# A gated linear recurrence on one core: the decay exponents from a running sum of log f on VectorE instead of TensorE's products with a 0/1 table

## The chip, the core and the metric

The kernel runs as one program on one core of a Trainium2 chip. The metric is its device time in microseconds, the median of several executions. The core's engines run side by side, each strictly in the order of its own instructions: TensorE (PE; its weight loads are shown as PEld), VectorE (DVE), ScalarE (ACT), GpSimd (POOL) and SyncE (SP), which starts transfers. They wait for each other through semaphores.

## What is computed

One layer of a streaming encoder for 1024 prompt frames and 32 sample frames of 1024 channels: a condition step, a token mixer, and a two-stage mixture of experts. The change is in one of the mixer's two kinds of heads, the gated recurrence. Cut to what matters:

```python
def hgrn2_chunk(S, q, k, v, logf):
    b = jnp.cumsum(logf, axis=1)                       # running sum over the frames of a chunk
    inter = jnp.einsum('blhk,bhkv->blhv', q * jnp.exp(b), S)
    diff = b[:, :, None] - b[:, None, :]
    dec = jnp.exp(jnp.where(causal[None, :, :, None, None], diff, -jnp.inf))
    A = jnp.einsum('blhk,bmhk,blmhk->bhlm', q, k, dec)
    intra = jnp.einsum('bhlm,bmhv->blhv', A, v)
    bl = b[:, -1]
    k_dec = k * jnp.exp(bl[:, None] - b)
    S_new = jnp.exp(bl)[..., None] * S + jnp.einsum('blhk,blhv->bhkv', k_dec, v)
    return S_new, intra + inter
```

There are four such heads and four retention heads, whose decay is a constant; each has 128 channels. Both end in a norm per head and a gate.

## The kernel before

The program goes through five phases: condition, mixers, output, experts, combine. The mixers (`phase_mixers`) run in four rounds (`R`), one for each pair of a retention head and a gated head. A round has two parts.

In the first, TensorE makes four of the round's eight projections transposed, in 12 pieces of 352 frames (`turned_piece`), among them the forget gate (whose log is `log_f`, channels on the partitions and frames along the row), the key `hk` and the query `hq`. In the second it goes over NT = 9 tiles of frames: tile 0 is the 32 sample frames, tiles 1 to 8 are 128 prompt frames each. The four other projections of tile i are `project(i, 0)` and `project(i, 1)`, twelve products of 512 columns each.

The products of q and k under a decay are split into seven levels, with halves of 64, 32, 16, 8, 4, 2 and 1 frames (`LEVELS`). At each level the exponent of a frame is the size of the sum of log f between it and the frame at the middle of its pair of halves. With the two others (from the frame to the tile's end, and from its start to the frame) a tile has nine rows of exponents for 128 frames. They are made so: `turn_log(i)` turns the tile's `log_f` over on TensorE, ScalarE's `log_high(i)` and VectorE's `log_low(i)` split it into a high and a low part, and `exponents(i)` multiplies both with `steps`, a table of 0 and 1 with 9 x 128 columns, into three places of PSUM, one of which is a projection's bank. ScalarE's `decays(i)` takes exp of them into `decay`. VectorE multiplies these with q and k (`queries(i)`, `keys(i)`).

Each engine's order in a round is written out by hand as a loop over i, in which stages of different tiles stand beside each other. VectorE's turn i is: `state(i - 2)`, `scored(i - 1)` (which begins with `qd_t`, L1184), `gated(i - 2)`, `queries(i)`, `keys(i)`, `log_low(i + 1)`, `rotary(i)` (which ends with `rot`, L1220). ScalarE's turn i is: `squares_of(i - 2)`, `decays(i)`, `normalise(i - 2)`, `copies(i - 1)` (`turned`, L791), `wide_levels(i - 1)`, `log_high(i + 1)`, `values(i)`, `decayed_keys(i)` (`k_dec`, L823), and a store's start. TensorE's turn i is: `exponents(i)`, `project(i, 0)`, in turns 2 and 5 `condition` (64 small products of 1.96 us together, L1026), `scores(i - 1)` (three transposes, L964 and L965, and the level products, L973 to L985), `turn_out(i - 2)` (L1036), `retention_scores(i - 1)` (L992), `project(i, 1)`, `mix(i - 1)` (L1006 to L1016). Behind the last tiles the first three pieces of the next round stand between them (`next_piece`).

Three waits close these orders into a ring, all in the code before and after: ScalarE's `k_dec` of tile i waits for VectorE's `rot` of tile i (L821), `copies(i)` stands behind it in ScalarE's order, and VectorE's `qd_t` of tile i waits for `copies(i)` (L1182).

## Time and profile before

| | |
|---|---|
| time before, median of 3 runs | 1232.65 us (1231.58 to 1233.64) |
| span of the profiled execution | 1229.3 us; 3.35 us less than the median, which also holds what lies around the first and last instruction |
| granted TensorE clock, mean | 0.946 of full speed |
| busy: PE, PEld, DVE, ACT, POOL | 1092.9, 896.2, 708.3, 601.9, 106.0 us |
| mixer rounds' stretch, 105.6 to 630 us: PE, DVE, ACT busy | 504.45, 254.40, 238.78 of 524.4 us |
| the four rounds' tiles | the first `qd_t` of a tile of 128 frames stands at 127.92, 269.79, 411.49 and 553.24 us |

A page's busy time counts an engine's instructions from start to end. Consecutive ones overlap by a little, so that what one costs its engine is the distance from its start to the next one's start. An idle time stands in brackets behind the instruction that ended it, with the one whose end released it.

### The profile page before, as it was taken

What the parts mean: (1) busy time and instruction counts of PE and PEld (TensorE: products, weight loads), DVE (VectorE), ACT (ScalarE), POOL (GpSimd) and SP (SyncE); (2) the same over time, 40 slices, a digit from 0 to 9 for tenths busy, and PEclk for the clock granted to TensorE, in tenths of its full rate; (3) what the DMA queues carried; (4) which work ended last, traced back from release to release, by engine and by line L of the source; (5) the groups of instructions that cost most, each with busy time, mean ns of one, the idle gap of its engine ahead of it and who ended that gap; (6) DMA issues with size and microseconds to landing.
All of it is one profiled execution on the core that took longest, in us unless ns stands there. A gap on an engine that the chain in (4) does not pass through costs nothing. (4 is left out here: it accounts for less than half of the span.)

```text
span 1229.3 us, 26353 instructions
## 1 busy us (share of the span) xinstructions
PE 1092.9 (89%) x8820; PEld 896.2 (73%) x8821; DVE 708.3 (58%) x1321; ACT 601.9 (49%) x1226; POOL 106.0 (9%) x237
## 2 busy tenths in 40 slices
PE   4689999999999999999949999549999998999936
PEld 4588788977898778977837878337887776778722
DVE  4623555245632565326645675777996774767538
ACT  5534445334553444534453222156886674767433
POOL 0000000000000000000000011120011001100150
PEclk9799999999999999999969999659999999999968
DMA  8532222141221321223227341469999996989465
GB/s 334 200 92 74 80 83 60 36 140 53 68 70 55 97 79 35 65 74 118 82 64 218 103 155 60 139 201 337 392 393 359 310 332 218 367 314 353 187 245 206
DMA packets 202399, 210.53 MB, mean 171 GB/s; under 512 B 15612, under 2 KB 169076, under 8 KB 202036
## 3 DMA queue, kind: packets, MB, share of 16 engines
q1 hardware_dynamic: 183120, 177.25, 43.3%
q0 software_dynamic: 5712, 18.23, 4.1%
q10 hardware_dynamic: 13492, 13.96, 3.2%
q8 instruction: 58, 0.95, 0.3%
q14 instruction: 17, 0.14, 0.0%
HBM read 185.32 MB, written 24.08 MB: 170 GB/s over the span
## 5 line engine op out<-in xcount | busy, mean ns | idle before, releaser
L2007 DVE TENSOR_TENSOR experts_w_lo<-all_raw_more,experts_w_hi 128x2048 fp32r<-128x2048 f32 x48 | 108.3, 2287 | 7.2 <-ACT experts_w_hi L1888 7.2
L2007 DVE TENSOR_TENSOR experts_w_lo<-all_raw,experts_w_hi 128x2048 fp32r<-128x2048 f32 x48 | 109.5, 2284 | 4.9 <-ACT experts_w_hi L1888 4.9
L910 PE MATMUL early_ps_proj<-mixers_w_hi,early_h_hi 128*128 128x512 f32 x256 | 106.4, 416 | 2.5 <-ACT mixers_decay L743 2.5
L2175 PE MATMUL experts_ps_g<-experts_w_hi,experts_x_hi 128*128 128x512 f32 x256 | 104.8, 409 | 2.3 <-DVE experts_x_lo L2013 2.3
L912 PE MATMUL early_ps_proj<-mixers_w_hi,early_h_lo 128*128 128x512 f32 x256 | 101.3, 396 | 0.0
L2177 PE MATMUL experts_ps_g<-experts_w_hi,experts_x_lo 128*128 128x512 f32 x256 | 101.1, 395 | 0.0
L2176 PE MATMUL experts_ps_g<-experts_w_lo,experts_x_hi 128*128 128x512 f32 x256 | 100.9, 394 | 0.0
L911 PE MATMUL early_ps_proj<-mixers_w_lo,early_h_hi 128*128 128x512 f32 x256 | 100.7, 394 | 0.0
L1184 DVE TENSOR_TENSOR mixers_qd_t<-mixers_turned,early_tables 128x128 f32<-128x128 f32 (+1 forms) x36 | 10.1, 281 | 152.6 <-ACT mixers_turned L791 135.3
L1888 ACT ACTIVATE experts_w_hi<-all_raw 128x2048 fp32r<-128x2048 f32 x48 | 91.5, 1910 | 3.0 <-DMA all_raw<-in_W_up_e_dram 2.1
L1888 ACT ACTIVATE experts_w_hi<-all_raw_more 128x2048 fp32r<-128x2048 f32 x48 | 91.6, 1912 | 1.3 <-DMA all_raw_more<-in_W_up_e_dram 0.7
L1082 DVE TENSOR_TENSOR mixers_w_lo<-all_raw,mixers_w_hi 128x1024 fp32r<-128x1024 f32 x24 | 28.6, 1221 | 74.3 <-ACT mixers_w_hi L693 74.3
L2175 PEld LDWEIGHTS experts_ps_g<-experts_w_hi,experts_x_hi 128*128 128x128 f32 x256 | 48.8, 190 | 14.8 <-issue 4.7
L910 PEld LDWEIGHTS early_ps_proj<-mixers_w_hi,early_h_hi 128*128 128x128 f32 x256 | 48.3, 189 | 14.1 <-issue 3.2
L1513 PE MATMUL output_ps_o<-output_w_lo,output_o_hi 128*128 128x512 f32 (+1 forms) x144 | 58.0, 403 | 0.0
L1512 PE MATMUL output_ps_o<-output_w_hi_in_more,output_o_hi 128*128 128x512 f32 (+1 forms) x108 | 45.7, 423 | 12.5 <-DVE output_o_lo L1543 12.5
L2177 PEld LDWEIGHTS experts_ps_g<-experts_w_hi,experts_x_lo 128*128 128x128 f32 x256 | 48.6, 190 | 10.8
L912 PEld LDWEIGHTS early_ps_proj<-mixers_w_hi,early_h_lo 128*128 128x128 f32 x256 | 48.1, 188 | 11.2
L2176 PEld LDWEIGHTS experts_ps_g<-experts_w_lo,experts_x_hi 128*128 128x128 f32 x256 | 48.8, 191 | 9.1
L911 PEld LDWEIGHTS early_ps_proj<-mixers_w_lo,early_h_hi 128*128 128x128 f32 x256 | 48.5, 190 | 8.6
L2194 PE MATMUL experts_ps_y<-experts_w_hi,experts_h_hi 128*128 128x512 f32 x128 | 52.4, 409 | 0.4 <-DVE experts_h_lo L2041 0.4
L673 POOL TENSOR_TENSOR mixers_norm<-mixers_norm 128x2 f32<-128x2 f32 (+1 forms) x36 | 6.9, 192 | 523.1 <-ACT mixers_mean_sq L774 523.1
(365 smaller groups left out, 2816.9 us busy)
## 6 DMA issues: line engine op xcount, KB each, us to landing
all_raw_more<-in_W_down_e_dram SPq DMA_DIRECT2D x128, 256.0 KB, 6.0
all_raw<-in_W_gate_e_dram SPq DMA_DIRECT2D x96, 256.0 KB, 4.8
all_raw<-in_W_up_e_dram SPq DMA_DIRECT2D x96, 256.0 KB, 5.9
all_raw<-in_W_in_dram SPq DMA_DIRECT2D x32, 512.0 KB, 4.6
all_raw<-in_W_ada_dram SPq DMA_DIRECT2D x32, 512.0 KB, 5.0
condition_w_ada_in<-in_W_ada_dram SPq DMA_DIRECT2D x4, 2048.0 KB, 11.9
all_raw_more<-in_W_gate_e_dram SPq DMA_DIRECT2D x32, 256.0 KB, 7.4
all_raw_more<-in_W_up_e_dram SPq DMA_DIRECT2D x32, 256.0 KB, 7.6
```

The lines of the kernel that those rows point to most:

```text
L910: pe.matmul(out, xhi, whi, start=(k == 0), stop=False)
L911: pe.matmul(out, xhi, wlo, start=False, stop=False)
L912: last = pe.matmul(out, xlo, whi, start=False, stop=(k == KD - 1))
L1082: dve.tensor_tensor(low_of(u), raw[:, u % 4], f32(high_of(u)), ALU.subtract).then_inc(lo_done, 1)
L1512: pe.matmul(out, hi, w_hi[k][:, at], start=(k == 0), stop=False)
L1513: pe.matmul(out, hi, w_lo[:, k, at], start=False, stop=False)
L1888: act.activation(w_hi[:, 2 * p:2 * p + 2], raw_pair[p], ACT.Copy).then_inc(hi_done, 1)
L2007: dve.tensor_tensor(w_lo[:, 2 * p:2 * p + 2], raw_pair[p], f32(w_hi[:, 2 * p:2 * p + 2]), ALU.subtract).then_inc(lo_done, 1)
L2175: pe.matmul(out, x_hi[:, k, :], w_hi[:, c, at], start=(k == 0), stop=False)
L2176: pe.matmul(out, x_hi[:, k, :], w_lo[:, c, at], start=False, stop=False)
L2177: ins = pe.matmul(out, x_lo[:, k, :], w_hi[:, c, at], start=False, stop=(k == KD - 1))
L2194: pe.matmul(ps_y[:, m_, :], h_hi[:, f, :], w_hi[:, 8 + f, at], start=(f == 0), stop=False)
```

## The change

The table `steps`, its load, its copy, `turn_log`, `log_high`, `log_low` and `exponents` are gone. In their place VectorE makes `spans(i)`: a running sum of the tile's `log_f` along the row (`tensor_tensor_scan` with a row of ones), a wait for it, eight subtractions of 128 columns (the tile's last value, and at each level the value at the middle of each pair), a wait for those, and one pass over 896 numbers that clears their sign bit. ScalarE's exp then reads SBUF, in one instruction of 128 and one of 1024 columns, with a factor of -1 for the second. The tile of 32 frames has shorter rows and five levels. TensorE's waits for `exp_done` are gone. No other engine's order changes.

```diff
-LATE = dict(steps=(len(LEVELS) + 2) * P)
-    between = lambda ref: ((m > ref) & (m <= l)) | ((m > l) & (m <= ref))
-    c["steps"] = np.stack([m > l, *(between(l // (2 * h) * (2 * h) + h - 1) for h in LEVELS), m <= l], 1)
...
-        steps = sb("steps", [P, 9, P], F32R)
-        lf_hi = sb("lf_hi", [P, P], F32R)
-        lf_lo = sb("lf_lo", [P, P], F32R)
+        run_f = sb("run_f", [P, P])
+        span = sb("span", [P, 8, P])
...
-            sp.dma_start(decay.rearrange("p c l -> p (c l)"), a["consts"][:, N_KEPT + N_TABLES:])\
-              .then_inc(fetched, 16)
...
-                def log_high(i):
-
-                    w = frames(i)
-                    act.wait_ge(lft_done, n[9] + (i + 1))
-                    act.wait_ge(d_done, n[9] + i)
-                    act.activation(lf_hi[0:w, :], ps_tr[0:w, 3, :], ACT.Copy).then_inc(lfh_done, 1)
...
-                    act.activation(decay[:, 8, 0:w], ps_cum[:, 0:w], ACT.Exp)
-                    act.activation(decay[:, 4:8, 0:w], ps_d[:, :, 0:w], ACT.Exp)
-                    front = ps_p[(i + 1) % 2].rearrange("p (c l) -> p c l", l=P)
-                    for lo, hi in [(0, 4)] if w == P else [(0, 1), (3, 4)]:
-                        last = act.activation(decay[:, lo:hi, 0:w], front[:, lo:hi, 0:w], ACT.Exp)
+                    act.activation(decay[:, 8, 0:w], run_f[:, 0:w], ACT.Exp)
+                    for lo, hi in [(0, 8)] if w == P else [(0, 1), (3, 8)]:
+                        last = act.activation(decay[:, lo:hi, 0:w], span[:, lo:hi, 0:w], ACT.Exp, scale=-1.0)
...
-                            pe.wait_ge(exp_done, n[9] + 1)
...
-                        if k == 7 and i + 1 < NT:
-                            turn_log(i + 1)
...
-                    pe.wait_ge(exp_done, n[9] + min(i + 2, NT))
...
-                    if i == 0 or 1 < i < NT:
-                        exponents(i)
-                    if i == 0:
-                        turn_log(1)
-                    elif i < NT:
+                    if 0 < i < NT:
                         project(i, 0)
-                    if i == 1:
-                        exponents(1)
...
-                def log_low(i):
+                def spans(i):
 
                     w = frames(i)
-                    dve.wait_ge(lfh_done, n[9] + (i + 1))
-                    dve.tensor_tensor(lf_lo[0:w, :], ps_tr[0:w, 3, :], f32(lf_hi[0:w, :]), ALU.subtract)\
-                       .then_inc(lfl_done, 1)
+                    if i == 0:
+                        dve.wait_ge(logf_done, n[1] + 1)
+                    dve.wait_ge(exp_done, n[9] + i)
+                    dve.tensor_tensor_scan(run_f[:, 0:w], s.const("ones", 0, w), log_f[:, at(i):at(i) + w], 0.0,
+                                           ALU.mult, ALU.add).then_inc(sum_done, 1)
+                    dve.wait_ge(sum_done, n[9] + (i + 1))
+                    b = run_f[:, 0:w]
+                    dve.tensor_tensor(span[:, 0, 0:w], b, b[:, w - 1:w].broadcast_to([P, w]), ALU.subtract)
+                    for c, h in enumerate(LEVELS, 1):
+                        if 2 * h > w:
+                            continue
+                        pairs = b.rearrange("p (b l) -> p b l", l=2 * h)
+                        last = dve.tensor_tensor(span[:, c, 0:w].rearrange("p (b l) -> p b l", l=2 * h), pairs,
+                                                 pairs[:, :, h - 1:h].broadcast_to([P, w // (2 * h), 2 * h]), ALU.subtract)
+                    last.then_inc(level_done, 1)
+                    dve.wait_ge(level_done, n[9] + (i + 1))
+                    lo = 1 if w == P else 3
+                    size = span[:, lo:8, 0:w].bitcast(I32)
+                    dve.tensor_scalar(size, size, 0x7FFFFFFF, None, ALU.bitwise_and).then_inc(d_done, 1)
...
                     if i + 1 < NT:
-                        log_low(i + 1)
+                        spans(i + 1)
                     if 0 < i < NT:
                         rotary(i)
```

On VectorE, in turn 2 of a round (names as above; `_hk` is the key, `mixers_qkv` the projections), before:

```order
L1118 TENSOR_TENSOR mixers_q_lv<-mixers_decay,mixers_hq 128x896
L1129 TENSOR_TENSOR mixers_k_lv<-mixers_decay,mixers_hk 128x1024
L1105 REGISTER_ALU
L1106 TENSOR_TENSOR mixers_lf_lo<-mixers_ps_tr,mixers_lf_hi 128x128
L1213 TENSOR_TENSOR mixers_qk_cos<-mixers_qkv,early_tables 128x256
L1213 TENSOR_TENSOR mixers_qk_sin<-mixers_qkv,early_tables 128x256
L1219 TENSOR_TENSOR mixers_rot<-mixers_qk_cos,mixers_qk_sin 128x2x64
L1220 TENSOR_TENSOR mixers_rot<-mixers_qk_cos,mixers_qk_sin 128x2x64
```

and with the change (the scan is printed here under the name of its instruction's kind, SCALAR_TENSOR_TENSOR):

```order
L1075 TENSOR_TENSOR mixers_q_lv<-mixers_decay,mixers_hq 128x896
L1086 TENSOR_TENSOR mixers_k_lv<-mixers_decay,mixers_hk 128x1024
L1049 SCALAR_TENSOR_TENSOR mixers_run_f<-all_consts_sb,mixers_log_f 128x128
L1051 REGISTER_ALU
L1053 TENSOR_TENSOR mixers_span<-mixers_run_f 128x128
L1058 TENSOR_TENSOR mixers_span<-mixers_run_f 128x128 x7
L1064 TENSOR_SCALAR mixers_span<-mixers_span 128x896
L1170 TENSOR_TENSOR mixers_qk_cos<-mixers_qkv,early_tables 128x256
L1170 TENSOR_TENSOR mixers_qk_sin<-mixers_qkv,early_tables 128x256
L1176 TENSOR_TENSOR mixers_rot<-mixers_qk_cos,mixers_qk_sin 128x2x64
L1177 TENSOR_TENSOR mixers_rot<-mixers_qk_cos,mixers_qk_sin 128x2x64
```

One subtraction between `keys` and `rotary` has become ten instructions of arithmetic.

On TensorE, between `mix(4)` and `project(6, 0)`, before:

```order
L1014 MATMUL mixers_ps_o<-mixers_qkv,mixers_a_hg 128x128
L1016 MATMUL mixers_ps_o<-mixers_s_prompt,mixers_q_in 128x128
L952 MATMUL mixers_ps_lv<-mixers_steps,mixers_lf_hi 128x128
L953 MATMUL mixers_ps_lv<-mixers_steps,mixers_lf_lo 128x128
L952 MATMUL early_ps_d<-mixers_steps,mixers_lf_hi 128x512
L953 MATMUL early_ps_d<-mixers_steps,mixers_lf_lo 128x512
L952 MATMUL early_ps_proj<-mixers_steps,mixers_lf_hi 128x512
L953 MATMUL early_ps_proj<-mixers_steps,mixers_lf_lo 128x512
L910 MATMUL early_ps_proj<-mixers_w_hi,early_h_hi 128x512
```

and with the change:

```order
L960 MATMUL mixers_ps_s<-mixers_qkv,mixers_turned 128x128
L964 MATMUL mixers_ps_o<-mixers_qkv,mixers_a_hg 128x128
L966 MATMUL mixers_ps_o<-mixers_s_prompt,mixers_q_in 128x128
L890 MATMUL early_ps_proj<-mixers_w_hi,early_h_hi 128x512
L891 MATMUL early_ps_proj<-mixers_w_lo,early_h_hi 128x512
```

Six products, of 128 and 512 columns, have gone from between the last of `mix` and the first of `project`.

## Rows read from the trace of the kernel before

**Rows 1.** Waits of the mixer rounds: who waited for whom, us in total, times, longest us
```profile
DVE mixers_qd_t L1184 <- ACT mixers_turned L791: 135.3, 32, 6.2
...
PEld mixers_ps_lv L973 <- issue: 10.5, 32, 1.1
```

**Rows 2.** Timeline of VectorE in the second round, tiles 4 to 6: start us, us
```profile
303.33 0.35 DVE L1189 TENSOR_TENSOR mixers_masked<-mixers_ps_lv,early_tables 128x192 f32<-128x192 f32 x1
303.71 0.50 DVE L1195 TENSOR_REDUCE mixers_a_dg<-mixers_masked 128x32 f32<-128x192 f32 x1
...
305.43 0.28 DVE L1117 TENSOR_TENSOR mixers_q_in<-mixers_decay,mixers_hq 128x128 f32<-128x128 f32 x1
305.63 1.08 DVE L1118 TENSOR_TENSOR mixers_q_lv<-mixers_decay,mixers_hq 128x896 f32<-128x896 f32 x1
...
307.77 0.28 DVE L1106 TENSOR_TENSOR mixers_lf_lo<-mixers_ps_tr,mixers_lf_hi 128x128 fp32r<-128x128 f32 x1
...
313.51 0.29 DVE L1184 TENSOR_TENSOR mixers_qd_t<-mixers_turned,early_tables 128x128 f32<-128x128 f32 x1 [3.74 <-ACT mixers_turned L791]
...
319.16 0.28 DVE L1220 TENSOR_TENSOR mixers_rot<-mixers_qk_cos,mixers_qk_sin 128x128 f32<-128x128 f32 x1
...
323.69 0.29 DVE L1184 TENSOR_TENSOR mixers_qd_t<-mixers_turned,early_tables 128x128 f32<-128x128 f32 x1 [3.73 <-ACT mixers_turned L791]
```

**Rows 3.** Timeline of ScalarE in the same place
```profile
309.28 0.40 ACT L823 ACTIVATE mixers_k_dec<-mixers_rot,mixers_kd_col 128x128 f32<-128x128 f32 x1 [1.93 <-DVE mixers_rot L1220]
...
311.13 0.26 ACT L739 ACTIVATE mixers_decay<-mixers_ps_lv 128x128 f32<-128x128 f32 x1
...
312.47 0.62 ACT L782 ACTIVATE mixers_normed<-mixers_ps_o,mixers_norm 128x128 f32<-128x128 f32 x2
312.99 0.49 ACT L791 ACTIVATE mixers_turned<-mixers_ps_tr 128x384 f32<-128x384 f32 x1
```

**Rows 4.** Timeline of VectorE: first instruction after its long wait, tiles 1, 3, 4, 7
```profile
269.79 0.29 DVE L1184 TENSOR_TENSOR mixers_qd_t<-mixers_turned,early_tables 128x128 f32<-128x128 f32 x1 [6.19 <-ACT mixers_turned L791]
...
291.20 0.29 DVE L1184 TENSOR_TENSOR mixers_qd_t<-mixers_turned,early_tables 128x128 f32<-128x128 f32 x1 [4.75 <-ACT mixers_turned L791]
...
303.12 0.29 DVE L1184 TENSOR_TENSOR mixers_qd_t<-mixers_turned,early_tables 128x128 f32<-128x128 f32 x1 [5.46 <-ACT mixers_turned L791]
...
334.54 0.29 DVE L1184 TENSOR_TENSOR mixers_qd_t<-mixers_turned,early_tables 128x128 f32<-128x128 f32 x1 [1.76 <-ACT mixers_turned L791]
```

**Rows 5.** Timeline of TensorE around one tile's exponents
```profile
295.54 0.39 PE L1016 MATMUL mixers_ps_o<-mixers_s_prompt,mixers_q_in 128*128 128x128 f32 x2
295.99 0.33 PE L952 MATMUL mixers_ps_lv<-mixers_steps,mixers_lf_hi 128*128 128x128 f32 x1
...
297.24 0.40 PE L910 MATMUL early_ps_proj<-mixers_w_hi,early_h_hi 128*128 128x512 f32 x1
```

**Rows 6.** Groups of instructions by shape, VectorE, then ScalarE: busy, mean ns
```profile
L1136 DVE TENSOR_SCALAR mixers_hk<-mixers_hk,early_bound 128x1056 f32<-128x1056 f32 x4 | 3.1, 764 | 0.0
...
L1725 DVE TENSOR_TENSOR_SCAN output_first<-all_consts_sb,output_n_of 128x16 f32<-128x16 f32 x1 | 0.3, 256 | 0.0
...
L1731 DVE TENSOR_TENSOR_SCAN output_tiles<-all_consts_sb,output_extra 128x16 f32<-128x16 f32 x1 | 0.2, 192 | 0.0
...
L757 ACT ACTIVATE mixers_log_f<-mixers_log_f 128x1056 f32<-128x1056 f32 x4 | 4.3, 1085 | 0.0
```

**Rows 7.** Busy us by stretch: PE, PEld, DVE, ACT, POOL, granted clock, DMA share, GB/s
```profile
622.00:624.00 2.00, 0.85 (x28) 0.54 (x29) 1.72 (x7) 0.57 (x2) 0.00 (x0) 1.00 0.00 0
...
626.00:628.00 2.00, 0.79 (x4) 0.79 (x4) 0.52 (x2) 1.00 (x3) 0.33 (x2) 0.56 0.03 4
...
730.00:732.00 2.00, 1.87 (x16) 1.77 (x16) 1.69 (x11) 0.00 (x0) 0.00 (x0) 1.00 1.04 353
732.00:734.00 2.00, 0.32 (x1) 0.33 (x2) 1.93 (x4) 0.00 (x0) 0.00 (x0) 0.51 1.14 368
...
738.00:740.00 2.00, 2.00 (x8) 1.57 (x8) 1.86 (x5) 0.71 (x1) 0.00 (x0) 0.78 0.00 0
```

More of the change, by code:

```diff
@@ L73 @@
               k_decay=2 * HEADS, s_decay=2 * HEADS)
-LATE = dict(steps=(len(LEVELS) + 2) * P)
-CONSTS = {**KEPT, **TABLES, **LATE}
+CONSTS = {**KEPT, **TABLES}
 N_KEPT, N_TABLES = sum(KEPT.values()), sum(TABLES.values())
-AT = {name: at for part in (KEPT, TABLES, LATE) for name, at in zip(part, np.cumsum([0, *part.values()]).tolist())}
+AT = {name: at for part in (KEPT, TABLES) for name, at in zip(part, np.cumsum([0, *part.values()]).tolist())}
 def width(i):
@@ L514, in phase_mixers @@
         bank = [ps_p[0], ps_p[1], ps_d.rearrange("p c l -> p (c l)")]
-        wide, ps_cum, ps_a = ps_lv[:, 256:384], ps_lv[:, 384:512], ps_tr[:, 3, :]
+        wide, ps_a = ps_lv[:, 256:384], ps_tr[:, 3, :]
         lv = ps_lv[:, 0:(SMALL + 1) * 32].rearrange("p (s l) -> p s l", l=32)
@@ L524, in phase_mixers @@
         tr_done, qkt_done, qd_done = sem("tr_done"), sem("qkt_done"), sem("qd_done")
-        lft_done, lfh_done, lfl_done, d_done, exp_done = (sem("lft_done"), sem("lfh_done"), sem("lfl_done"),
-                                                          sem("d_done"), sem("exp_done"))
+        sum_done, level_done, d_done, exp_done = (sem("sum_done"), sem("level_done"), sem("d_done"),
+                                                  sem("exp_done"))
         summed = sem("summed")
@@ L540, in phase_mixers @@
                   f_done, logf_done, roped, rot_done, v_done, kdec_done, tr_done, qkt_done, qd_done,
-                  lft_done, lfh_done, lfl_done, d_done, exp_done, summed, ql_done, kl_done, lv_done, ra_done, masked_done,
+                  sum_done, level_done, d_done, exp_done, summed, ql_done, kl_done, lv_done, ra_done, masked_done,
                   ah_done, ahc_done, ar_done, o_done, s_done, ms_done, seed_log, seed_done, norm_step,
@@ L651, in _ @@
             late_stores(R - 1)
-            sp.wait_ge(fetched, 16 * 7)
+            sp.wait_ge(fetched, 16 * 6)
         @block.gpsimd
@@ L716, in read_block @@
                                 act.wait_ge(lv_done, n[9])
+                                act.wait_ge(sum_done, n[9])
                             act.activation(log_f[:, some_frames], src, ACT.Sigmoid)
@@ L757, in _ @@
                 act.activation(log_f[:, :], log_f[:, :], ACT.Ln).then_inc(logf_done, 1)
-                log_high(0)
                 read_block(3)
@@ L846, in _ @@
                         wide_levels(i - 1)
-                    if i + 1 < NT:
-                        log_high(i + 1)
                     if 0 < i < NT:
@@ L925, in project_sample @@
                     last.then_inc(proj_done, 1)
-                def turn_log(i):
-                    w = frames(i)
-                    if i == 0:
-                        pe.wait_ge(logf_done, n[1] + 1)
-                    pe.wait_ge(lfl_done, n[9] + i)
-                    pe.wait_ge(ar_done, n[9] + max(i - 1, 0))
-                    pe.transpose(ps_tr[0:w, 3, :], log_f[:, at(i):at(i) + w], ident).then_inc(lft_done, 1)
-                def exponents(i):
-                    w = frames(i)
-                    pe.wait_ge(lfl_done, n[9] + (i + 1))
-                    pe.wait_ge(exp_done, n[9] + i)
-                    pe.wait_ge(v_done, n[9] + i)
-                    pe.wait_ge(masked_done, n[9] + max(i - 1, 0))
-                    pe.wait_ge(ahc_done, n[8] + max(i - 2, 0))
-                    if i == 0:
-                        pe.wait_ge(t_read, n[12] + 12)
-                        pe.wait_ge(cleared, 2)
-                    front = ps_p[(i + 1) % 2].rearrange("p (c l) -> p c l", l=P)
-                    parts = [(ps_cum[:, 0:w], steps[0:w, 8, 0:w]), (ps_d[:, :, 0:w], steps[0:w, 4:8, 0:w])]
-                    parts += [(front[:, lo:hi, 0:w], steps[0:w, lo:hi, 0:w])
-                              for lo, hi in ([(0, 4)] if w == P else [(0, 1), (3, 4)])]
-                    for out, table in parts:
-                        pe.matmul(out, lf_hi[0:w, :], table, start=True, stop=False)
-                        last = pe.matmul(out, lf_lo[0:w, :], table, start=False, stop=True)
-                    last.then_inc(d_done, 1)
                 def scores(i):
@@ L1045, in _ @@
                 for p in range(3, 12):
-                    if p == 11:
-                        turn_log(0)
                     turned_piece(p // 3, p % 3, n[8] + (p // 3 + 1), (t_read, n[12] + (p - 2)))
@@ L1066, in _ @@
                     if i >= NT:
-                        next_piece(i - NT + 1, (exp_done, n[9] + 9))
+                        next_piece(i - NT + 1, (v_done, n[9] + 9))
                     if i >= 2:
@@ L1084, in _ @@
             split(1, PRIMED)
-            dve.wait_ge(fetched, 16)
-            dve.tensor_copy(steps[:, :, :], decay[:, :, :]).then_inc(cleared, 1)
+            dve.wait_ge(cleared, 1)
             with dve.Fori(0, R) as g:
@@ L1138, in _ @@
                     split(u, n[8])
-                log_low(0)
+                spans(0)
                 def state(i):
```

1 line of the change is left out of this document (removed).

## Prediction, made before the changed kernel ran

> **What bounds the kernel now.** I began with the waits of the mixer rounds, since only these are touched. VectorE stands before `qd_t` for 135.3 us in 32 waits, and what ends each is ScalarE's `turned` [rows 1]. At first sight that is slack of an engine which is busy half of the time, while TensorE is busy for 504 of the stretch's 524 us. The timelines tell another story. Take the tile whose `qd_t` starts at 313.51. VectorE works without a pause until `rot` ends at 319.16 + 0.28 = 319.44; then the next `qd_t` starts at 323.69, behind 3.73 us of idle time [rows 2]. In between ScalarE works through what stands behind its wait for `rot`: one turn earlier it starts `k_dec` at 309.28, then come the store's start and the squares, the three exps from 311.13, `normed` at 312.47 and `turned` at 312.99 [rows 3], whose end at 313.48 releases the `qd_t` of 313.51. So the two engines form a ring: VectorE's leg 5.93 us, ScalarE's leg 319.44 to 323.69 = 4.25 us, together 10.18 us, which is exactly the distance between the two `qd_t`. Neither leg overlaps the other, since `k_dec` waits for `rot` and `qd_t` for `turned`. TensorE has about the same amount of work in a turn and is nearly always busy, but it waits too: 10.5 us in 32 waits before the level products [rows 1], for ScalarE's exps. Only where a turn has an extra load on TensorE is the ring not the bound: before tile 4 (`condition`, 1.96 us) VectorE idles 5.46 us, before tile 1 6.19 us [rows 4], against 3.74 and 3.73 in plain turns [rows 2]. So the surplus over the ring is 1.73 and 2.46 us there. The 4.75 us before tile 3 [rows 4] are ScalarE's own (it starts the sample states' stores in that turn), so they are part of a leg and no cover.
>
> **What the change removes.** On TensorE the six products take from 295.99 to 297.24, 1.25 us a tile, with the wait ahead of them up to 1.45 us from the last of `mix` (295.54, two products of 0.11 us distance each) [rows 5]; the transpose adds about 0.1. That is some 45 us of TensorE's time in 32 tiles. Since TensorE is not in the ring, I count it as nothing; what it is worth if I am wrong is the first rival. On VectorE `log_low` goes: its neighbour of the same shape starts 0.20 us ahead of the next instruction (305.43 to 305.63) though it lasts 0.28 [rows 2]; so 0.20 us less. ScalarE's `log_high` stands behind `turned` and ahead of `k_dec`, in the time in which ScalarE waits for VectorE anyway (1.93 us before `k_dec`, [rows 3]): nothing. The load of the table before the first round: nothing, VectorE has long waits there.
>
> **What it adds on VectorE, between `keys` and `rotary`, thus on the leg.**
> - Eight subtractions of 128 columns: seven at the distance of 0.20 us, the last one whole, 0.28, and 0.03 for the wait on it (`masked` ends at 303.68, the reduction that waits for it starts at 303.71 [rows 2]). Together 1.71 us. The broadcast middle column costs nothing extra, as `q_lv` has one too and its 1.08 us for 896 columns [rows 2] lie on one line with 0.28 for 128: 1.04 ns a column, 0.147 us fixed.
> - The scan of 128 columns. The trace has only two scans of 16 columns, 192 and 256 ns [rows 6]. Lower end: the price of a subtraction, 0.28. Upper end: all that the dearer one has above the fixed 0.147 grows with the columns, 6.8 ns each, 1.02 us. By the cheaper one it is 0.31 (ordinary slope) to 0.51 (all of its excess by column); I take the middle, 0.41, and 0.03 for the wait.
> - The sign pass over 896 numbers, one source, in SBUF. The nearest row is a tensor_scalar of 1056 columns with 764 ns [rows 6], by proportion 0.65 us; if the integer type costs it that rate, it is `q_lv`'s 1.08. I take 0.65, less the 0.08 overlap: 0.57.
>
> Sum 2.72, less 0.20 for `log_low`: 2.52 us a tile (2.39 to 3.56 by the ends). The Trainium skill ("DVE: opcode table, instruction layouts, handler registers and perf-mode slots", section 6) says that the built-in scan program runs at half throughput; at two cycles a column that is an estimate of 0.41 us, and the sum would be the same. The skill ("VectorE: DVE Perf Modes", the tier table) gives a one-source pass over 4-byte data in SBUF double rate and a two-source one single rate; the trace agrees for floats, 764 ns for 1056 columns against 1.08 us for 896, and no row here shows it for a bitwise operation.
>
> **ScalarE's leg.** Before: 128 + 512 + 512 columns from 311.13 to 312.47, 1.34 us with the small gap ahead of `normed`. After: the 128 (0.26), then 1024 columns from SBUF; 1056 such columns take 1085 ns [rows 6], so 1.05 for 1024. Start to end 0.16 + 1.05 to 0.26 + 1.05: 1.21 to 1.31. I count no change (at most 0.1 us either way). The exponents for this exp are ready early, since `spans(i + 1)` stands ahead of `rotary(i)`.
>
> **The sum.** The ring goes from 10.18 to 12.70 us in a plain turn. Before `qd_t` of tile 0 comes `spans(1)`, before that of tile 1 `spans(2)`, and so on; none stands before that of tile 8. `spans(0)` lies in the round's first part, where VectorE waits for weights. `spans(1)`: nothing (0 to 2.5), as TensorE no longer has the exponents of tiles 0 and 1 ahead of the first scores, and ScalarE's exps then come at about the same time as now. `spans(2)`: 2.52 against a surplus of 2.46, nothing. `spans(3)` to `spans(8)`: 6 x 2.52 = 15.1, less the 1.73 before tile 4: 13.4 us a round, 53.6 in four. The tiles now stand 64.75 us apart from the first to the seventh (269.79 to 334.54 [rows 4]); I expect 78.
>
> Then the clock. TensorE will have under 9 us of work in a ring of 12.7, and it lies so that some 5 us of each turn hold little: a pause until `rot`, three transposes, tiny level products, a pause until `turned`. Such stretches exist: at 622 to 624 us TensorE is busy for 0.85 of 2 us, and at 626 to 628 the clock is 0.56; behind the 0.32 us of 732 to 734 it is 0.51 and comes back at 738 to 740 (0.78) [rows 7]. So I expect the lower level (1.2 GHz) in parts of most turns. In turns with `spans` that is hidden: `project(i, 1)` may run at half rate, since VectorE comes to `rotary` only 7.1 us after `qd_t` (5.93 - 1.19 + 2.52 - 0.20). In the turn of tile 7 there is no `spans`, and from there to the next round TensorE is the bound; about 6 us at half rate lose up to 3 there. I take 2 in 8 of 10 rounds: 6.4 us in four.
>
> 53.6 + 6.4 = 60. The profiled execution has a span of 1229.3, so its span would become 1289.3; with the 3.35 us outside, or on the median of 1232.65 directly: **1293 us**.
>
> **The rivals.**
> - *TensorE was the bound and the gain comes through.* For it: 504 of 524 us busy, and almost no wait of PE itself. Then 1.35 us a tile and about 1 in tile 0 come off: 4 x (8 x 1.35 + 1) = 47, 1186 us. It needs VectorE's and ScalarE's legs to take under some 8.8 us together with the ten new instructions, and they take 10.18 without them. It would decide only if a part of ScalarE's leg ran beside VectorE's, which the order on ScalarE excludes. 6 in 100.
> - *The new VectorE work is dearer.* Scan 1.02, sign pass at single rate (+0.43): 1.04 us a tile more, in seven tiles a round: +29, 1322 us. Either alone gives 1305 to 1310. 17 in 100.
> - *The clock makes TensorE the bound.* If it stays at the lower level in all of a turn, TensorE's 8.8 us become some 15 at most (the small products and pauses don't double), over the ring's 12.7 by 2.3: 28 tiles, +64, 1357; in half of the turns 1325. Against it: once project runs twelve products without a pause the clock comes back, as behind 738 us. The skill ("TensorE: Matmul & The Clock Gate", Part 1) says that idle time throttles the array to 1.2 GHz and sustained work releases it; the rows agree with both halves. 7 in 100.
> - *The forecast, with its small terms either way* (no clock loss, scan 0.31: 1283; exp and `spans(1)` at their upper ends: 1306): 69 in 100. 1 in 100 for no change.
>
> **Range and chances.** 1275 to 1322 leaves out the first rival, most of the clock's, and the far end of the dear one. One from no change can be told here at about 0.2%. Faster 0.06, same 0.01, slower 0.93.
>
> **What would show it.** In the changed profile: `qd_t` starts 12.7 us apart, still released by `turned`, with VectorE's idle time before it near 3.7 us in every turn from tile 1 on, the 5.46 gone; the scan near 0.41, the sign pass near 0.65, each subtraction 0.28; TensorE's busy time in the rounds down by about 45 us with new waits for `rot` and for `normed` or `turned`; a clock below 1.00 in the rounds. The prediction is wrong if `qd_t` stands closer than 10 us, if its idle time shrinks as the new work grows, or if the wait before it is ended by TensorE.

## The result, and the profile after

The changed kernel takes 1300.7 us (median of 4 runs, 1296.68 to 1302.65) against 1232.9 (4 runs, 1231.58 to 1233.64): the ratio is 1.0539, 95% interval 1.0513 to 1.0565. It is slower by 68 us, near the forecast of 1293 and inside its range. The profiled execution has a span of 1294.9 us (before 1229.3) and a granted clock of 0.916 (before 0.946).

The waits of the mixer rounds, of the changed kernel from 105 to 700 us, answer to [rows 1]:

```profile
DVE mixers_qd_t L1141 <- ACT mixers_turned L776: 125.8, 32, 6.4
ACT mixers_k_dec L808 <- DVE mixers_rot L1177: 101.9, 36, 4.8
ACT mixers_qkv L797 <- PE early_ps_proj L892: 89.7, 32, 5.8
PE mixers_ps_ot L986 <- ACT mixers_normed L767: 63.2, 24, 4.6
```

VectorE still waits for ScalarE's `turned`, nearly as long in total as before, although it has some 80 us more to do (335.23 us busy in the rounds, 254.40 before). That is how a ring looks: more work on one leg does not eat the waiting time of that leg. What has grown is ScalarE's wait for `rot`, and TensorE now waits 63.2 us for `normed`.

VectorE's timeline of a plain turn of the changed kernel (start, duration, instruction, idle time in brackets) answers to [rows 2]:

```profile
328.09 0.29 DVE L1141 TENSOR_TENSOR mixers_qd_t<-mixers_turned,early_tables 128x128 f32<-128x128 f32 x1 [3.74 <-ACT mixers_turned L776]
...
331.61 1.22 DVE L1086 TENSOR_TENSOR mixers_k_lv<-mixers_decay,mixers_hk 128x1024 f32<-128x1024 f32 x1
332.75 0.42 DVE L1049 TENSOR_TENSOR_SCAN mixers_run_f<-all_consts_sb,mixers_log_f 128x128 f32<-128x128 f32 x1
333.20 0.29 DVE L1053 TENSOR_TENSOR mixers_span<-mixers_run_f 128x128 f32<-128x128 f32 x1
333.41 1.50 DVE L1058 TENSOR_TENSOR mixers_span<-mixers_run_f 128x128 f32<-128x128 f32 x7
334.94 0.63 DVE L1064 TENSOR_SCALAR mixers_span<-mixers_span 128x896 int32<-128x896 int32 x1
335.48 0.42 DVE L1170 TENSOR_TENSOR mixers_qk_cos<-mixers_qkv,early_tables 128x256 f32<-128x256 f32 x1
...
336.48 0.28 DVE L1177 TENSOR_TENSOR mixers_rot<-mixers_qk_cos,mixers_qk_sin 128x128 f32<-128x128 f32 x1
...
341.02 0.29 DVE L1141 TENSOR_TENSOR mixers_qd_t<-mixers_turned,early_tables 128x128 f32<-128x128 f32 x1 [3.74 <-ACT mixers_turned L776]
```

The four lines from 332.75 on, up to the next instruction's start at 335.48, are the change: 2.73 us, less the 0.20 of `log_low`, 2.53. The idle time ahead of `qd_t` is 3.74, as before, and its releaser is the same. (This turn also holds `ada_row`, 0.20 us, and is therefore 12.93; the next one is 12.70.) ScalarE's leg behind `rot`, in its own timeline, answers to [rows 3]:

```profile
336.80 0.40 ACT L808 ACTIVATE mixers_k_dec<-mixers_rot,mixers_kd_col 128x128 f32<-128x128 f32 x1 [4.76 <-DVE mixers_rot L1177]
...
338.65 0.29 ACT L727 ACTIVATE mixers_decay<-mixers_run_f 128x128 f32<-128x128 f32 x1
338.85 1.04 ACT L729 ACTIVATE mixers_decay<-mixers_span 128x1024 f32<-128x1024 f32 x1
339.98 0.62 ACT L767 ACTIVATE mixers_normed<-mixers_ps_o,mixers_norm 128x128 f32<-128x128 f32 x2
340.50 0.49 ACT L776 ACTIVATE mixers_turned<-mixers_ps_tr 128x384 f32<-128x384 f32 x1
```

From 338.65 to 339.98 are 1.33 us for two exps where three took 1.34: the leg is unchanged. The starts of `qd_t`, one by one, give the distances from tile to tile. Second round, us, worked out from the timelines of each kernel:

| tile to tile | 0-1 | 1-2 | 2-3 | 3-4 | 4-5 | 5-6 | 6-7 | 7-8 |
|---|---|---|---|---|---|---|---|---|
| before | 12.43 | 10.20 | 11.21 | 11.92 | 10.39 | 10.18 | 10.85 | 9.99 |
| after | 12.54 | 12.73 | 15.39 | 12.72 | 12.93 | 12.70 | 13.40 | 10.97 |

(15.39 is the odd one: 13.73 in the first and third round, 14.70 in the fourth.) The two windows of 4 us in which TensorE runs at the lower level, busy or half idle, and the one behind them:

```profile
298.00:302.00 4.00, 2.28 (x8) 2.00 (x9) 1.95 (x7) 2.33 (x7) 0.58 (x3) 0.58 0.01 1
302.00:306.00 4.00, 4.00 (x14) 3.19 (x13) 3.97 (x12) 0.18 (x1) 0.00 (x0) 0.56 0.00 0
306.00:310.00 4.00, 4.00 (x26) 3.42 (x24) 2.89 (x10) 0.82 (x2) 0.00 (x0) 1.00 0.12 34
```

Columns: span of time and its length, busy time of PE, PEld, DVE, ACT and POOL with their instructions, granted clock, share and GB/s of DMA. 0.58 and 0.56 are mostly 1.2 GHz, the lower level. TensorE is busy without a pause in the second window and still at that level; in the third it is back at 2.4 GHz.

### The profile page after: what moved, and what is told of

Same layout as the page of the kernel before. It is cut to its first block and busy times, and to the rows that moved or that the text cites. A ratio compares the mean times of both kernels' runs of the same rounds, so it can differ in the third digit from the quotient of the medians.

```text
span 1294.9 us, 25902 instructions
## 1 busy us (share of the span) xinstructions
PE 1080.3 (83%) x8560; PEld 884.9 (68%) x8561; DVE 789.6 (61%) x1636; ACT 593.6 (46%) x1154; POOL 106.3 (8%) x237
## 5 line engine op out<-in xcount | busy, mean ns | idle before, releaser
L890 PE MATMUL early_ps_proj<-mixers_w_hi,early_h_hi 128*128 128x512 f32 x256 | 121.7, 475 | 0.0
L891 PE MATMUL early_ps_proj<-mixers_w_lo,early_h_hi 128*128 128x512 f32 x256 | 114.0, 445 | 0.0
L892 PE MATMUL early_ps_proj<-mixers_w_hi,early_h_lo 128*128 128x512 f32 x256 | 112.3, 439 | 0.0
L986 PE MATMUL mixers_ps_ot<-all_consts_sb,mixers_normed 128*128 128x128 f32 (+1 forms) x72 | 17.2, 327 | 66.7 <-ACT mixers_normed L767 66.7
L892 PEld LDWEIGHTS early_ps_proj<-mixers_w_hi,early_h_lo 128*128 128x128 f32 x256 | 56.3, 220 | 14.5
L890 PEld LDWEIGHTS early_ps_proj<-mixers_w_hi,early_h_hi 128*128 128x128 f32 x256 | 57.0, 223 | 12.7 <-issue 1.6
L891 PEld LDWEIGHTS early_ps_proj<-mixers_w_lo,early_h_hi 128*128 128x128 f32 x256 | 57.0, 223 | 10.8
L808 ACT ACTIVATE mixers_k_dec<-mixers_rot,mixers_kd_col 128x128 f32<-128x128 f32 (+1 forms) x36 | 14.5, 402 | 101.9 <-DVE mixers_rot L1177 101.9
L797 ACT ACTIVATE mixers_qkv<-early_ps_proj 128x512 f32<-128x512 f32 x32 | 19.1, 597 | 89.7 <-PE early_ps_proj L892 89.7
L2133 PEld LDWEIGHTS experts_ps_g<-experts_w_lo,experts_x_hi 128*128 128x128 f32 x256 | 48.6, 190 | 11.2 <-issue 2.2
L986 PEld LDWEIGHTS mixers_ps_ot<-all_consts_sb,mixers_normed 128*128 128x128 f32 (+1 forms) x72 | 8.7, 160 | 69.3 <-issue 68.9
```

Of the source, the lines that this page charges most:

```text
L797: act.activation(qkv[:, b, :], ps_p[b][:, :], ACT.Copy).then_inc(v_done, 1)
L890: pe.matmul(out, xhi, whi, start=(k == 0), stop=False)
L891: pe.matmul(out, xhi, wlo, start=False, stop=False)
L892: last = pe.matmul(out, xlo, whi, start=False, stop=(k == KD - 1))
L986: last = pe.transpose(ps_ot[:, c, 0:w], normed[0:w, c, :], ident[0:w, 0:w])
L2133: pe.matmul(out, x_hi[:, k, :], w_lo[:, c, at], start=False, stop=False)
```

## The experiments

The kernel before ran on the same chips: 1234 us (1233.9 to 1234.2 as the median of each group of runs).

**The VectorE work alone, on the kernel before.** TensorE, ScalarE and every dependence stay; VectorE gets a scan, six subtractions and a sign pass over 640 numbers behind `log_low`. Nobody reads their results.

```diff
                         log_low(i + 1)
+                        spans(i + 1)      # scan, 6 subtractions, sign pass over 640
```

> The kernel before, all of it, with spans-like work added on VectorE between log_low and rotary, whose results nobody reads: the scan, six of the eight subtractions and the sign pass over 640 columns, 2.17 us a tile by the rows of the changed kernel (0.45 + 1.31 + 0.41). TensorE and ScalarE do exactly what they did before. Ring theory (VectorE's leg and ScalarE's leg add up): plain turns 10.18 + 2.17 = 12.35 us, six of them a round less the 1.73 us of surplus before tile 4, 11.3 a round, 45 in all: 1275 to 1285 us. Rival (the loss comes from what changed on TensorE and ScalarE: lower clock, exps from SBUF): VectorE is busy half of the time and hides it, 1233 to 1240 us.

Measured: 1288.45 us (1285.61 to 1292.33), ratio 1.0438 (1.0405 to 1.0470). Plain turns take 12.45 where they took 10.18, which is the 2.27 us of added work, whole, and the idle time has not moved:

```profile
333.17 0.41 DVE L1116 TENSOR_TENSOR_SCAN mixers_run_f<-all_consts_sb,mixers_log_f 128x128 f32<-128x128 f32 x1
333.62 0.29 DVE L1120 TENSOR_TENSOR mixers_span<-mixers_run_f 128x128 f32<-128x128 f32 x1
333.82 1.09 DVE L1125 TENSOR_TENSOR mixers_span<-mixers_run_f 128x128 f32<-128x128 f32 x5
335.02 0.49 DVE L1131 TENSOR_SCALAR mixers_span<-mixers_span 128x640 int32<-128x640 int32 x1
335.43 0.42 DVE L1238 TENSOR_TENSOR mixers_qk_cos<-mixers_qkv,early_tables 128x256 f32<-128x256 f32 x1
...
340.98 0.29 DVE L1209 TENSOR_TENSOR mixers_qd_t<-mixers_turned,early_tables 128x128 f32<-128x128 f32 x1 [3.75 <-ACT mixers_turned L794]
```

So most of the loss needs nothing but VectorE's work on the leg. The time lies 3 us above the range that was expected. The turn of `condition` (tile 3 to 4) is 14.02 and 14.08 us in the first two rounds, 12.54 and 13.18 in the others. In the two long ones TensorE, which still has its exponents there, starts the turn at the lower level (granted clock 0.50 from 157 to 161 and from 314 to 318 us; 0.77 and 0.57 in the others), and VectorE waits 1 us for `log_high`. Tile 7 to 8 grows as well, to 11.09, 11.07 and 10.56 in the first three rounds, nearly as much as in the kernel after: the longer ring brings the lower level with it, without any change on TensorE.

**TensorE's part alone, halved, on the kernel before.** The products with the low part of log f are left out (the exponents are then less exact).

```diff
-                        pe.matmul(out, lf_hi[0:w, :], table, start=True, stop=False)
-                        last = pe.matmul(out, lf_lo[0:w, :], table, start=False, stop=True)
+                        last = pe.matmul(out, lf_hi[0:w, :], table, start=True, stop=True)
```

> The kernel before without the products with the low part of log f (three of six a tile, about 0.6 us on TensorE; the low part is still made, so the exponents are those of the high part alone). Ring theory: plain turns stay at 10.18 us, only turns with a surplus on TensorE gain, 2 to 3 a round by up to 0.6: 5 to 7 us faster, 1226 to 1229. Rival (TensorE is the bound in all turns): 32 x 0.6 = 20 us faster, 1213.

Measured: 1227.08 us (1225.16 to 1229.69), ratio 0.9945 (0.9921 to 0.9969). Plain turns: 10.17 to 10.20, unchanged. Only where TensorE had a surplus over the ring does it gain: tile 0 to 1 falls from 12.43 to 11.87, tile 3 to 4 from 11.92 to 11.35, the way to the next round from 54.55 to 53.97. The first two in four rounds and the third in three come to 6.2 us, of 6.8 by the ratio. So half of the six products is worth about this much in this order. What all six are worth was not measured.

**The clock, on the kernel after.** Ten products of 512 columns into a place that nobody reads, behind the level products of turns 2 to 8.

```diff
                         scores(i - 1)
+                    if 2 <= i < NT:
+                        keep_warm(i)
```

> The changed kernel with ten more products of 512 columns on TensorE in turns 2 to 8, behind the level products and ahead of the wait for normed, into a bank that nobody reads: 2.3 us a turn of extra work, 65 us in all. Ring theory: plain turns stay at 12.71 us, and the granted clock is 1.00 in most of the tiles; what the lower clock costs (tile 1, the turn of tile 7 and the next round's start, 1 to 2 us a round) goes away: 1291 to 1299 us, a gain of 2 to 9. Rival 1 (the clock is a main cause of the loss): a gain of 20 or more. Rival 2 (TensorE is on the path in the changed kernel): up to 65 us slower.

Measured: 1302.59 us (1299.42 to 1305.3), ratio 1.0566 (1.0529 to 1.0602): no gain, a miss. The clock did what it should (1.00 in all windows from 298 to 318 us, where the kernel after shows 0.58 and 0.56), plain turns stayed at 12.73, tile 7 to 8 came back from 10.97 to 9.98, and the way to the next round from 54.98 to 54.47. But tile 1 to 2, next to a turn with `condition`, grew from 12.73 to 14.83, and so in every round. VectorE's timeline of this run, behind the `qd_t` of tile 1, shows why: it has a new wait for TensorE.

```profile
288.20 0.29 DVE L1151 TENSOR_TENSOR mixers_qd_t<-mixers_turned,early_tables 128x128 f32<-128x128 f32 x1 [4.63 <-ACT mixers_turned L776]
291.52 0.29 DVE L1170 TENSOR_TENSOR mixers_a_ret<-mixers_ps_tr,early_tables 128x128 f32<-128x128 f32 x1 [1.89 <-PE mixers_ps_tr L942]
303.03 0.29 DVE L1151 TENSOR_TENSOR mixers_qd_t<-mixers_turned,early_tables 128x128 f32<-128x128 f32 x1 [3.93 <-ACT mixers_turned L776]
```

So the clock costs about 1.0 + 0.5 us in each of the first three rounds (0.7 + 0.5 in the third), and the cure costs 2.1. It costs up to another 1.0 in tile 0 to 1 of some rounds, where these products do not reach (below). That it costs nothing in plain turns is shown: they did not move with the clock at 1.00.

**The ring opened at one place: `rotary` first.** The kernel after with two calls of VectorE exchanged.

```diff
-                    if i + 1 < NT:
-                        spans(i + 1)
                     if 0 < i < NT:
                         rotary(i)
+                    if i + 1 < NT:
+                        spans(i + 1)
```

> The changed kernel with rotary(i) ahead of spans(i + 1) on VectorE: the same instructions, only the order differs. Ring theory: ScalarE's k_dec and squares now run beside the spans, and only its exps wait for them (2.7 us behind rot in place of 1.85): ScalarE's leg 5.2 us, VectorE's leg 5.73, 10.9 us a plain turn in place of 12.71, 1245 to 1258 us. Rival (VectorE's total work per tile, 9.1 us, or its added 2.5 us as such sets the time): no change, 1297 to 1303.

Measured: 1254.17 us (1253.02 to 1255.14), ratio 1.0170 (1.0143 to 1.0197). Now the idle time takes up the work, as VectorE's timeline shows:

```profile
329.51 0.28 DVE L1177 TENSOR_TENSOR mixers_rot<-mixers_qk_cos,mixers_qk_sin 128x128 f32<-128x128 f32 x1
329.71 0.42 DVE L1049 TENSOR_TENSOR_SCAN mixers_run_f<-all_consts_sb,mixers_log_f 128x128 f32<-128x128 f32 x1
...
332.70 0.34 DVE L1112 SCALAR_TENSOR_TENSOR mixers_s_prompt<-mixers_s_prompt,mixers_last_f,mixers_ps_s 128x128 f32<-128x128 f32 x1
334.74 0.29 DVE L1141 TENSOR_TENSOR mixers_qd_t<-mixers_turned,early_tables 128x128 f32<-128x128 f32 x1 [1.70 <-ACT mixers_turned L776]
```

1.70 in place of 3.74. Plain turns take 10.69, and 47 us of the 68 are gone with the same instructions.

**ScalarE's leg shortened too.** `spans` behind `rotary`, and on ScalarE `copies` and `normalise` ahead of `decays`, so that the exps of the next tile no longer stand between `rot` and `turned`.

```diff
-                    if i < NT:
-                        decays(i)
+                    if 1 <= i <= NT:
+                        copies(i - 1)
...
-                    if 1 <= i <= NT:
-                        copies(i - 1)
+                    if i < NT:
+                        decays(i)
```

> The kernel after with rotary(i) ahead of spans(i + 1), and on ScalarE copies(i - 1) and normalise(i - 2) ahead of decays(i). Theory (the ring through k_dec, copies, qd_t sets the turn): in the last run with rotary ahead, a plain turn took 10.7 us with 1.7 to 1.9 us idle ahead of qd_t, of which the two exps on ScalarE (1.34 us) were a part. With them behind the copy the ring falls by up to 1.3 us to 9.3 to 9.5, close to VectorE's own work of about 8.9 us; about 7 turns in 4 rounds by 1.2 us is 34 us: 1218 to 1235 us. Rival (TensorE holds the turn at 10.7, since it was already waiting little): within 5 us of 1254.

Measured: 1211.54 us (1210.15 to 1215.82), ratio 0.9829 (0.9805 to 0.9854), faster than the kernel before and than expected. Some turns take 9.03 with no idle time ahead of `qd_t`. In others the wait is now for TensorE: in tile 3 to 4, the turn of `condition`, 12.06 us long, ScalarE's `turned` waits 2.58 us for TensorE's transposes.

**TensorE's order as well.** `turn_out` behind `project(i, 1)`, and this cut in two halves around `retention_scores`.

```diff
-                    if i >= 2:
-                        turn_out(i - 2)
+                    if 1 <= i < NT:
+                        project(i, 1, 0)
                     if 1 <= i <= NT:
                         retention_scores(i - 1)
                     if 1 <= i < NT:
-                        project(i, 1)
+                        project(i, 1, 1)
+                    if i >= 2:
+                        turn_out(i - 2)
```

> As the run before it, and on TensorE turn_out(i - 2) stands behind project(i, 1), which is cut in two halves around retention_scores(i - 1), so that TensorE does not wait for normed ahead of its projection. Theory: the turn becomes VectorE's own work, 8.9 to 9.2 us, and the time 1200 to 1225 us, below the kernel before. Rival (TensorE did not wait there for anything that counted): the same as the run before it within 3 us; or the later turn_out delays the output's store and the time goes up by some us.

Measured: 1201.23 us (1196.22 to 1203.51), ratio 0.9742 (0.9724 to 0.9760), the fastest kernel of this study. VectorE's timeline of a plain turn, with hardly a gap in 9.05 us:

```profile
297.75 0.28 DVE L1144 TENSOR_TENSOR mixers_qd_t<-mixers_turned,early_tables 128x128 f32<-128x128 f32 x1
...
299.43 0.61 DVE L1134 SCALAR_TENSOR_TENSOR mixers_o_out<-mixers_ps_ot,early_cols,mixers_gate 128x128 f32<-128x128 f32 x2
...
303.55 0.42 DVE L1052 TENSOR_TENSOR_SCAN mixers_run_f<-all_consts_sb,mixers_log_f 128x128 f32<-128x128 f32 x1
...
306.80 0.29 DVE L1144 TENSOR_TENSOR mixers_qd_t<-mixers_turned,early_tables 128x128 f32<-128x128 f32 x1
```

**The same order of TensorE alone, on the kernel after.**

> The kernel after with the change of TensorE's order alone (turn_out(i - 2) behind project(i, 1), which is cut in two around retention_scores). VectorE and ScalarE keep their order, and with it the ring of 10.18 + 2.53 us. Theory: plain turns stay at 12.7 us and the time within 6 us of 1300.7, since TensorE's 2.69 us of waiting for normed was no part of the ring. Rival (it was part of it): turns below 12 us, 1270 or less.

Measured: 1321.02 us (1318.25 to 1321.78), ratio 1.0706 (1.0688 to 1.0724): 20 us slower than the kernel after, where no change was expected. I had overlooked that `gated`, which uses what `turn_out` makes, stands in VectorE's order inside the leg:

```profile
345.97 0.29 DVE L1144 TENSOR_TENSOR mixers_qd_t<-mixers_turned,early_tables 128x128 f32<-128x128 f32 x1 [3.74 <-ACT mixers_turned L776]
...
349.30 0.61 DVE L1134 SCALAR_TENSOR_TENSOR mixers_o_out<-mixers_ps_ot,early_cols,mixers_gate 128x128 f32<-128x128 f32 x2 [1.74 <-PE mixers_ps_ot L987]
...
360.49 0.29 DVE L1144 TENSOR_TENSOR mixers_qd_t<-mixers_turned,early_tables 128x128 f32<-128x128 f32 x1 [3.73 <-ACT mixers_turned L776]
```

14.52 us for this turn (14.48 in the third round, 13.44 and 13.43 in the others): a third engine has come into the leg, and with it the clock, since the projection's first products ahead of `turn_out` run at the lower level there (three of them take 1.29 us, from 345.14 to 346.43, and at the higher level 0.69, from 351.05 to 351.74). The same order is worth 10 us once the ring is open, and costs 20 while it is closed.

**VectorE as the bound of the fastest order?** The sign pass twice, the first time into a place that nobody reads.

```diff
+                    dve.tensor_scalar(unread[:, lo:8, 0:w], size, 0x7FFFFFFF, None, ALU.bitwise_and)
```

> The fastest order (1201.2 us) with the sign pass made twice, the first time into a place that nobody reads: 0.55 to 0.63 us more of VectorE's work in a turn. Where qd_t had no idle time ahead of it in that run (5 or 6 of the 8 turns of a round), VectorE's own work is the turn, and each grows by the whole of it: 4 rounds by 6 to 8 turns by 0.6, 14 to 19 us, 1215 to 1220 us. If TensorE sets these turns and VectorE only just keeps up, it is 8 us or less.

Measured: 1206.55 us (1205.33 to 1207.63), ratio 0.9778 (0.9761 to 0.9794), 5.3 us more than the same order without it. The size is that of the second theory, but the plain turns behave as in the first, so both were too simple. The pass takes 0.55 us from start to start:

```profile
309.96 0.63 DVE L1068 TENSOR_SCALAR mixers_unread<-mixers_span 128x896 int32<-128x896 int32 x1
310.51 0.62 DVE L1069 TENSOR_SCALAR mixers_span<-mixers_span 128x896 int32<-128x896 int32 x1
311.05 0.34 DVE L1115 SCALAR_TENSOR_TENSOR mixers_s_prompt<-mixers_s_prompt,early_tables,mixers_ps_s 128x128 f32<-128x128 f32 x1
```

Plain turns grow from 9.05 to 9.42, about that less the 0.15 us that VectorE had idled ahead of `o_out` (299.08 to 299.43 for a distance of 0.20 elsewhere); there VectorE is the bound. The way from tile 4 to 5 stays at 11.1 to 11.2, that from tile 1 to 2 grows by 0.5, and tile 0 to 1 and 7 to 8 get shorter (9.84 to 9.31, 8.53 to 8.26). An empty idle time ahead of one instruction did not prove that its engine sets the turn; there were waits inside it.

**The same order on the kernel before.** Is it the order alone that gains? `rotary` ahead of `log_low`, and ScalarE's new order:

> The kernel before with the same two changes of order and nothing else: rotary(i) ahead of log_low(i + 1) on VectorE, and copies(i - 1) and normalise(i - 2) ahead of decays(i) on ScalarE. Its ring loses log_low (0.20 us) and the exps, 1.3 to 1.5 us, but TensorE is busy for nearly the whole of a plain turn of 10.18 us, its exponents included. Theory: the ring gives up at most what TensorE's idle time leaves, 0.2 to 0.6 us per turn: 1215 to 1230 us. Rival (log_low later delays the exponents on TensorE by more than the ring gains): 1235 to 1250.

Measured: 1341.54 us (1333.7 to 1346.36), ratio 1.0886 (1.0853 to 1.0920). The sign was the rival's, the size neither's. To see which half does it, ScalarE's order alone:

> The kernel before with ScalarE's new order alone (copies(i - 1) and normalise(i - 2) ahead of decays(i)); log_low stays ahead of rotary. If the 8.7% that both changes of order cost the kernel before came from log_low behind rotary (the high and low parts go back to TensorE, whose exponents stand ahead of the next projection, so that rotary and log_low are in a ring through TensorE), this one is free of that ring and comes out at 1215 to 1250 us. If it came from ScalarE's order (decays late frees the exponents' places late, and TensorE waits for them), this one is at 1290 to 1345 us.

Measured: 1324.61 us (1317.49 to 1326.08), ratio 1.0716 (1.0681 to 1.0752). It is ScalarE's order that costs most, some 91 of the 108 us. The waits of this run from 105 to 700 us have a new one, which the kernel before does not have at all:

```profile
DVE mixers_masked L1189 <- PE mixers_ps_lv L985: 69.1, 31, 3.1
```

The three engines' timelines, in a turn with `condition`:

```profile
338.57 0.63 ACT L743 ACTIVATE mixers_decay<-early_ps_proj 128x512 f32<-128x512 f32 x1
```
```profile
339.30 0.25 PE L973 MATMUL mixers_ps_lv<-mixers_q_lv,mixers_k_lv 128*32 128x64 f32 x2 [2.29 <-issue]
```
```profile
340.09 0.36 DVE L1189 TENSOR_TENSOR mixers_masked<-mixers_ps_lv,early_tables 128x192 f32<-128x192 f32 x1 [2.23 <-PE mixers_ps_lv L985]
```

The kernel before makes the exponents in PSUM, and TensorE's level products wait until ScalarE has read them (`exp_done`, a wait that the change removes). With the exps late, the level products start at 339.30, right behind the last exp's end at 339.20, and VectorE waits 2.23 us for them. So what opens the ring behind the change does not do so ahead of it: VectorE's and ScalarE's new order gives 1211.5 us with the change and 1341.5, the worst time of this study, without. (TensorE's new order was not tried on the kernel before.)

**The sample states' store.** The kernel after with ScalarE's start of that store in turn 6 in place of 3.

```diff
-                    if i == 3:
+                    if i == 6:
                         store_sample_states()
```

> The kernel after with ScalarE's start of the sample states' store in turn 6 in place of turn 3. In the trace after, the second of its two starts took 2.07 us in one round (0.41 before), and turns 2 to 3 of two rounds were 1.0 and 1.7 us longer. If the long starts come from what the queue meets in turn 3, they go, and the time falls by 2 to 4 us to 1296 to 1299; if they belong to the starts wherever they stand, turn 6 takes the excess and the time stays within 2 us of 1300.7.

Measured: 1294.09 us (1292.04 to 1299.52), ratio 1.0500 (1.0469 to 1.0531). This is below both forecasts (1296 to 1299, or no change), but the interval overlaps with that of the kernel after, so the 6.6 us (4.8 by the ratios) are not certain. In its trace the way from tile 2 to 3 is 12.71 to 12.73 in every round (13.73, 15.39, 13.73, 14.70 before it), and tile 5 to 6 is 13.73 to 13.76: the ordinary 1.02 us of the two starts have moved, and the excess of 1.66 and 0.97 has not come along.

## Why the prediction was right

- *The ring as the bound* (10.18 = 5.93 + 4.25): shown. Work put on the leg adds itself in full (12.45 with 2.27 more), work taken from TensorE does not count in plain turns (10.17 to 10.20 with three products less), and the same work behind `rot` is mostly covered (10.69).
- *The cost of `spans`, 2.52 us*: measured 2.53. The scan was 0.41 and is 416 ns, the sign pass 0.65 and is 627 ns, the eight subtractions 1.71 and are 1.74 with their wait (333.20 to 334.94). The dearer-VectorE rival is out.
- *Rule of the Trainium skill ("DVE: opcode table, instruction layouts, handler registers and perf-mode slots", section 6), half throughput for the scan*: the estimate of 0.41 from it agrees with the 416 ns measured. The Trainium skill ("VectorE: DVE Perf Modes", the tier table) gives double rate to a one-source pass over 4-byte floats in SBUF. The bitwise int32 pass, which no row of before showed, behaves the same: 627 ns for 896 columns, against the 1.08 us of `q_lv`.
- *ScalarE's leg unchanged*: 1.33 against 1.34 us.
- *6 x 2.52 - 1.73 a round, 53.6 in four*: from `qd_t` of tile 1 to that of tile 8 the four rounds grew by 59.2 us. Of these, 2.7 are tile 7 to 8 (the clock) and 2.7 the way from tile 2 to 3 (below); 53.8 remain. The turn of `condition` absorbed its surplus: 12.72 from 11.92 in the second round, with the idle time down from 5.46 to 3.74, as forecast.
- *`spans(1)` and `spans(2)` for nothing*: nearly. Tile 0 to 1 grew by 0.08 and 0.11 us in the first two rounds, and by 1.10 and 0.94 in the others, of which all but some 0.1 goes with the clock (next point). The idle time ahead of the `qd_t` of tile 1 fell only to between 4.60 and 5.06 us, where the forecast had it near 3.7. The first `qd_t` of the first round came 2.34 us later, close to the upper end of 2.5 that the prediction left for `spans(1)`. In the three kernels with ScalarE's new order on top of the change it is at 114.0 to 115.8 us (115.49 before), so the excess depends on the order of the turns 0 and 1; more was not settled.
- *The clock, 6.4 us*: at the place forecast it was mis-sized. It took 2.7 us in tile 7 to 8 and up to 1.2 in the ways to the next round, 3.9 us. Some 1.8 more goes with it where the prediction had nothing, in tile 0 to 1 of the third and fourth round, so the total of 5.7 is near 6.4 partly by luck. The first 5 us of the second round's turn and of the third's, of 12.54 and 13.53 us (columns as above):

```profile
275.20:280.20 5.00, 5.00 (x18) 3.43 (x18) 4.96 (x15) 0.60 (x1) 0.00 (x0) 0.70 0.29 86
433.60:438.60 5.00, 5.00 (x12) 3.43 (x11) 4.96 (x15) 0.00 (x0) 0.00 (x0) 0.50 0.25 73
```

  Of the projection's first twelve products seven run at the lower level in the first two rounds, twelve and eleven in the others. The kernel with the ten added products splits in the same way: 13.64 us with twelve in the first round, 12.56 to 12.59 with seven or eight in the others. The rival in which the clock makes TensorE the bound is out: with a clock of 1.00 the plain turns did not change.
- *TensorE's busy time down by 45 us in the rounds*: the profile of the kernel after hides it, since part of it ran at the lower clock (495.75 us, 505.05 before). At a granted clock of 0.99, in the fastest order, it is 468.41, so down by 37, where 45 were forecast.
- *What was missing*: the store's long start, 2.7 us in the profiled execution, and 2.3 at the start. The sum by the trace: 2.3 + 2.2 + 59.2 + 1.2 = 65.0 us at the last `qd_t`, of 65.6 in the span. The median stands 5.8 us above the span of the profiled run (3.35 before); that rest of 2.4 us was not looked into. Every execution of the kernel after takes about 1.8 us more than its span, so only that part of the 3.35 lies around the first and last instruction, and the profiled execution of the kernel after was the fastest of its four.
- *Small slips in the working*: the way from `qd_t` to `rotary` is 7.26 us by its own terms, not 7.1, as `log_low` was taken off twice (7.18 measured, from 341.02 to 348.20), and the case without clock loss and with the cheap scan adds up to 1284, not 1283. TensorE's 10.5 us of waiting before the level products were read as a wait for the exps, but the row names no releaser. Nothing hangs on them.

The part of the first rival that was wrong for this order, "about 45 us of TensorE's time are worth something", came true in another one: it needs the ring opened first.

## What to carry to other kernels

When two engines wait for each other by turns, compare the distance of one instruction to itself in the next turn with the sum of the legs, and ask of every added instruction whether it stands on a leg or behind the release. An engine that is busy half of the time can still have no slack, and the same change costs 68 us in one order and comes out 33 us ahead of the kernel before in another. After a change that removes a dependence, go over the order again: it was written around the waits that are now gone (here `exp_done` ahead of the level products), and the order that is then good may be a bad one without the change (here VectorE's and ScalarE's). Move one engine's order at a time only if its products are not used inside another engine's leg.

## What was not expected of the hardware

The second of two transfer starts on ScalarE's queue (64 KB from SBUF, 0.41 us as a rule) took 2 us at times. ScalarE's timeline of the kernel after, second round:

```profile
309.16 0.35 ACTq L814 DMA_DIRECT2D ut_state_ret_sample_dram<-mixers_s_sample  x1
309.60 2.07 ACTq L814 DMA_DIRECT2D t_state_hgrn_sample_dram<-mixers_s_sample  x1
311.72 0.28 ACT L750 ACTIVATE mixers_squares<-mixers_ps_o 128x128 f32<-128x128 f32 x1 [2.83 <-issue]
```

Over the four rounds it took, least, median and most:

```profile
L814 ACTq DMA_DIRECT2D t_state_hgrn_sample_dram<-mixers_s_sample x4: 415/894/2069, 152.8 to 626.1; - x4
```

In the kernel before it was never above 415 ns, with the start in turn 6 never above 424; with `rotary` first it reached 2142, in the fastest order 2078, with the sign pass twice 1962, with TensorE's new order alone 1915. With ScalarE's order but TensorE's old one it stayed at 413, and with the ten added products, which leave VectorE and ScalarE as they are in the kernel after, at 417. All the starts are close behind that of a 128 KB store on the same queue (0.55 us, 308.61 to 309.16), whether it is long or short. What makes some of them long stays open. It does matter: ScalarE can do nothing else in that time, and here it is on the ring.
